# Updating the sample matrix states of an mLSTM mixer half a sample at a time, spread over the later input tiles

## The edit

The 8 samples become 16 halves (two heads each), in an order in which the first two heads' halves come first. PE turns the value rows of heads 0 and 1 after tile 10 and those of heads 2 and 3 after tile 16; each group is stored by itself and broadcast by halves (256 KB per transfer) into eight places, each of which is used twice. Ten halves are updated by ACT and DVE between input tiles 16 and 21, one beside each of the output tiles 0 to 3, and one each beside output tiles 4 and 5. Nothing is left beside output tile 6 or behind the LayerNorm. The stores of the prompt's final states take other places in POOL's queue.

```diff
+HALVES = [(0, 0, 0), (1, 0, 1), (2, 0, 2), (3, 0, 3), (4, 0, 2), (5, 0, 3), (0, 1, 0), (1, 1, 1), (2, 1, 4), (3, 1, 5), (4, 1, 6),
+          (5, 1, 7), (6, 0, 0), (7, 0, 1), (6, 1, 4), (7, 1, 5)]
+NHALF = len(HALVES)
...
-        vb1 = [qkf[:, 0:D], qkf[:, D:2 * D], vtokf[:, 0:D], vtokf[:, D:2 * D], arena[:, DK_AT:DK_AT + D],
-               arena[:, DK_AT + D:DK_AT + 2 * D], ogf[:, 0:D], ogf[:, D:2 * D]]
+        half_rows = [ucsg[:, 0:512], ucsg[:, 512:1024], ogf[:, 4 * N:4 * N + 512], ogf[:, 4 * N + 512:4 * N + 1024],
+                     qkf[:, 0:512], qkf[:, 512:1024], qkf[:, 1024:1536], qkf[:, 1536:2048]]
...
+        vrow1 = [h1[0:NS, 4 + 2 * m:6 + 2 * m, 0:NP_] for m in range(2)]
...
 # PE
             weighted_values(0)
+            sample_value_rows(0)
             projection(T + 11, T + 12, 3)
...
             weighted_values(2)
+            sample_value_rows(1)
             projection(T + 17, T + 18, 3)
...
             projection(T + 20, T + 21, 3)
-            sample_value_rows(0)
-            sample_value_rows(1)
             head_square(1)
...
 # ACT
-            def scaled_states(b):
-
-                for h in range(MH):
-                    own.start(A_(Cs[:, h, b, :], Cs[:, h, b, :], ACT.Copy, scale=fwb[:, h, 1, b:b + 1]))
-                own.wait()
-                act.nop().then_inc(kv_ready, 1)
+            def take_sample_values1(m):
+
+                own.settle(A_(vrow1[m], see(act, ("vs1", m))[0:NS, :].rearrange("p (j n) -> p j n", j=2), ACT.Copy))
+                act.nop().then_inc(freed(("vs1", m)), 1)
+                act.nop().then_inc(vrow1_ready, 1)
+
+            def scaled_states(first, last):
+
+                for b, m, _ in HALVES[first:last]:
+                    act.wait_ge(psum_ready, J[("ns", b // 2)] + 1)
+                    for h in range(2 * m, 2 * m + 2):
+                        own.start(A_(Cs[:, h, b, :], Cs[:, h, b, :], ACT.Copy, scale=fwb[:, h, 1, b:b + 1]))
+                    own.wait()
+                    act.nop().then_inc(kv_ready, 1)
...
             size_of_sum(2)
+            take_sample_values1(1)
+            scaled_states(0, 2)
             round_tile(TIN1 + 17 + NSPLIT)
...
             squares(1)
+            scaled_states(2, 4)
             round_tile(TIN1 + 18 + NSPLIT)
...
             take_final_state(2)
+            scaled_states(4, 6)
             round_tile(TIN1 + 19 + NSPLIT)
...
             size_of_sum(3)
+            scaled_states(6, 8)
             round_tile(TIN1 + 20 + NSPLIT)
+            act.wait_ge(cnew_ready, 6)
             take_gate1(4)
...
             head_scale(1)
+            scaled_states(8, 10)
             round_tile(TIN1 + 21 + NSPLIT)
...
-            scaled_states(0)
             for i in range(NSPLIT):
                 round_tile(TOUT1 + NSPLIT + i)
-                scaled_states(i + 1)
+                scaled_states(10 + i, 11 + i)
                 if i >= 2:
                     square(2, i)
...
-            for b in range(NSPLIT + 1, NS):
-                scaled_states(b)
-                square(2, b - 1)
+            scaled_states(14, NHALF)
+            for k in range(4, KD - 1):
+                square(2, k)
...
 # DVE
+                if h >= 2:
+                    dve.wait_ge(vrow1_stored, 16 * (h - 1))
                 own.settle(V.tensor_tensor(h1[:, 2 * h:2 * h + 2, 0:NP_],
...
+            def new_states(first, last):
+
+                for k in range(first, last):
+                    b, m, slot = HALVES[k]
+                    dve.wait_ge(half_loaded[slot], 16 * (1 + [s for _, _, s in HALVES[:k]].count(slot)))
+                    dve.wait_ge(kv_ready, k + 1)
+                    for i, h in enumerate(range(2 * m, 2 * m + 2)):
+                        own.start(V.scalar_tensor_tensor(out=Cs[:, h, b, :], in0=half_rows[slot][:, i * MDV:(i + 1) * MDV],
+                                                         scalar=ki[:, h, b:b + 1], in1=Cs[:, h, b, :], op0=ALU.mult, op1=ALU.add))
                     own.wait()
                     dve.nop().then_inc(cnew_ready, 1)
...
             normed1(0)
+            new_states(0, 2)
             tile(17)
...
             centre(1)
+            new_states(2, 4)
             tile(18)
...
             tile(19)
+            new_states(4, 6)
             quotient(3)
             tile(20)
             normed1(1)
+            new_states(6, 8)
             take_state_products(2)
             tile(21)
+            new_states(8, 10)
             centre(2)
...
             for k in range(NSPLIT):
-                out_tile(2, k, g=TOUT1 + NSPLIT + k, state=(k // 2, 2 * (k % 2), 2))
-            for k in range(NSPLIT, KD - 1):
-                out_tile(2, k, state=(k - 2, 0, MH))
+                out_tile(2, k, g=TOUT1 + NSPLIT + k, states=(10 + k, 11 + k))
+            out_tile(2, 4, states=(14, 15))
+            out_tile(2, 5, states=(15, 16))
+            out_tile(2, 6)
             out_tile(2, 7)
             layernorm(2)
-            for b in range(5, NS):
-                new_sample_state(b, 0, MH)
...
 # POOL's queue
+            def load_half(k):
+
+                b, m, slot = HALVES[k]
+                pool.wait_ge(vrow1_stored, 16 * (m + 1))
+                used = [i for i in range(k) if HALVES[i][2] == slot]
+                if used:
+                    pool.wait_ge(cnew_ready, used[-1] + 1)
+                pool.dma_start(half_rows[slot], bc(vrows[b:b + 1, m * 512:(m + 1) * 512], [P, 512])).then_inc(half_loaded[slot], 16)
+
+            store_sample_values(0)
+            store_final_state(0)
+            pool.wait_ge(qk_ready, KD)
+            for k in range(4):
+                load_half(k)
+            store_final_state(1)
+            store_sample_values(1)
+            for k in range(4, 6):
+                load_half(k)
...
+            for k in range(6, 8):
+                load_half(k)
+            store_final_state(2)
+            pool.wait_ge(psum_ready, J[("ns", 3)] + 1)
+            for k in range(8, 14):
+                load_half(k)
+            store_final_state(3)
+            for k in range(14, NHALF):
+                load_half(k)
+            pool.wait_ge(cnew_ready, NHALF)
             pool.dma_start(A["o_Cs"], state[:, 0:8192]).then_inc(stored, 16)
```

More of the change, by code:

```diff
@@ L264, in decoder_step @@
         sg = ucsg[:, 3 * N:5 * N].rearrange("p (a n) -> p a n", a=2)
-        vrow1 = ucsg[0:NS, 0:D]
         qkf = region(KD * N)
@@ L374, in decoder_step @@
         kw_ready, h1_ready, dabs_ready = sem("kw_ready"), sem("h1_ready"), sem("dabs_ready")
-        vrow1_ready, vrow1_stored, vb1_loaded = sem("vrow1_ready"), sem("vrow1_stored"), [sem(f"vb1_loaded{b}") for b in range(NS)]
+        vrow1_ready, vrow1_stored, half_loaded = sem("vrow1_ready"), sem("vrow1_stored"), [sem(f"half_loaded{i}") for i in range(8)]
         qn_ready, kv_ready, cnew_ready = sem("qn_ready"), sem("kv_ready"), sem("cnew_ready")
@@ L1114, in sample_value_rows @@
             def sample_value_rows(m):
+                for i in range(4):
+                    wait_taken(pe, ("y", V1 + 4 * m + i))
                 out = job(("vs1", m))
@@ L1822, in _ @@
             size_of_sum(0)
+            take_sample_values1(0)
             round_tile(TIN1 + 11 + NSPLIT)
@@ L1915, in _ @@
             wait_layer1_stored(act)
-            act.wait_ge(cnew_ready, NS)
+            act.wait_ge(cnew_ready, NHALF)
             for t, (t0, n) in enumerate(TT):
@@ L2347, in layernorm, with out_tile @@
                     rest_of_x(n, 7)
-            def out_tile(n, k, g=None, state=None):
+            def out_tile(n, k, g=None, states=None):
                 if k < 2:
@@ L2360, in out_tile @@
                     rest_of_tiles(g, g + 1)
-                if state is not None:
-                    new_sample_state(*state)
+                if states is not None:
+                    new_states(*states)
                 if k == 5:
@@ L2973, in _, with store_final_state, store_sample_values @@
                 pool.dma_start(A["o_m"], rows[:, 4, NP_ - 1:N]).then_inc(stored1, 16)
-            for h in range(MH - 1):
+            def store_final_state(h):
                 pool.wait_ge(cout_ready, h + 1)
                 pool.dma_start(A["o_Cp"][:, h], Cout[:, h % 2, :]).then_inc(cp_stored[h], 16)
+            def store_sample_values(m):
+                pool.wait_ge(vrow1_ready, m + 1)
+                pool.dma_start(vrows[:, m * 512:(m + 1) * 512].rearrange("b (j n) -> b j n", j=2), vrow1[m]).then_inc(vrow1_stored, 16)
@@ L2990, in _ @@
-            pool.wait_ge(cnew_ready, NS)
+            for k in range(6, 8):
[8 more added lines that the diff above has]
+            pool.wait_ge(cnew_ready, NHALF)
             pool.dma_start(A["o_Cs"], state[:, 0:8192]).then_inc(stored, 16)
```

## What the kernel has to compute

```python
w_c = jnp.exp(b[:, -1] + m - m_new)
w_s = jnp.exp(b[:, -1:, :] - b + ic - m_new[:, None, :])
C_new = w_c[..., None, None] * C + jnp.einsum('bsh,bshk,bshv->bhkv', w_s, kc, vc)
...
y = jax.nn.sigmoid(o_pre) * h.reshape(bsz, L, ML_HEADS * ML_DV)
return y.astype(x.dtype) @ w_out, C_new, ...
# then x = LayerNorm(ALPHA * x + mix), and a top-2-of-8 mixture of experts
```

## Baseline

| | before |
|---|---|
| median of 3 runs | 1532.3 us (1531.07 to 1532.77) |
| time of the profiled execution | 1534.19 us |
| its span in the profile | 1532.4 us |
| PE / DVE / ACT / POOL busy | 97% / 83% / 72% / 3% |
| mean DMA rate | 302 GB/s |
| chain that ended last | PE 88%, DVE 5%, ACT 3%, issue 2%, DMA 1% |

### Profiler output for the unedited kernel

One profiled execution on the slowest core, in us unless ns is written; L12 is line 12 of the kernel. 1 busy time (PEld: TensorE's weight loads), 2 busy tenths in 40 slices (PEclk: granted clock), 3 DMA queues, 4 the chain that ended last, 5 costly groups with the idle time before them and its releaser, 6 DMA issues.

```text
span 1532.4 us, 24167 instructions
## 1 busy us (share of the span) xinstructions
PE 1493.4 (97%) x8496; PEld 1294.1 (84%) x8496; DVE 1267.6 (83%) x1538; ACT 1106.3 (72%) x1399; POOL 43.4 (3%) x66
## 2 busy tenths in 40 slices
PE   8999999999899899999999999999999999999997
PEld 8889899998788778888888888888888888888886
DVE  5646766756856879999999999999999999999997
ACT  6447644445756668788788788888788788788886
POOL 1000000000001000000000000000000000000000
PEclk9999999999999999999999999999999999999999
DMA  9342755673544369999999999999999999999992
GB/s 367 139 149 88 219 189 176 223 274 116 220 148 184 128 249 364 403 377 385 375 385 382 362 394 384 369 378 382 372 385 376 378 387 366 382 377 368 405 374 95
DMA packets 57172, 462.54 MB, mean 302 GB/s; under 512 B 7320, under 2 KB 7568, under 8 KB 25104
## 3 DMA queue, kind: packets, MB, share of 16 engines
q1 hardware_dynamic: 49344, 425.38, 71.7%
q0 software_dynamic: 5840, 26.91, 5.4%
q10 hardware_dynamic: 1920, 9.35, 1.6%
HBM read 446.24 MB, written 16.98 MB: 302 GB/s over the span
## 4 chain that ended last, share of the span: by engine, by line
PE 88%; DVE 5%; ACT 3%; issue 2%; DMA 1%; SPq 0%; DVEq 0%; ACTq 0%; POOL 0%
PE bank L620 27%; PE bank L621 26%; PE bank L622 26%; PE bank L1309 2%; DVE wlo L2708 1%; DMA ring<-in_w_moe 1%; ACT whi L1424 1%; DVE wlo L2013 1%; PE bank L778 1%; DMA m<-in_m 0%; PE bank L615 0%; DVE arena L2431 0%; ACT X L1626 0%; ACT high L1625 0%; PE bank L1270 0%
## 5 line engine op out<-in xcount | busy, mean ns | idle before, releaser
L2708 DVE TENSOR_TENSOR wlo<-ring,whi 128x1024 fp32r<-128x1024 f32 x672 | 804.8, 1222 | 64.7 <-ACT whi L1910 28.3
L1910 ACT ACTIVATE whi<-ring 128x1024 fp32r<-128x1024 f32 x672 | 711.4, 1065 | 164.9 <-PE bank L622 158.5
L620 PE MATMUL bank<-whi,high 128*128 128x512 f32 x1344 | 530.8, 395 | 1.1 <-DVE low L2800 0.8
L622 PE MATMUL bank<-whi,low 128*128 128x512 f32 x1344 | 524.0, 390 | 0.0
L621 PE MATMUL bank<-wlo,high 128*128 128x512 f32 x1344 | 523.4, 389 | 0.0
L620 PEld LDWEIGHTS bank<-whi,high 128*128 128x128 f32 x1344 | 252.5, 188 | 53.4 <-DVE wlo L2708 2.2
L622 PEld LDWEIGHTS bank<-whi,low 128*128 128x128 f32 x1344 | 252.3, 188 | 53.5
L621 PEld LDWEIGHTS bank<-wlo,high 128*128 128x128 f32 x1344 | 252.6, 188 | 49.8
L620 PE MATMUL bank<-high,whi 128*128 128x264 f32 x928 | 271.4, 292 | 7.8 <-issue 3.5
L621 PE MATMUL bank<-low,whi 128*128 128x264 f32 x928 | 265.5, 286 | 0.0
L622 PE MATMUL bank<-high,wlo 128*128 128x264 f32 x928 | 265.2, 286 | 0.0
(11 more groups left out here) (415 smaller groups left out, 1047.6 us busy)
## 6 DMA issues: line engine op xcount, KB each, us to landing
ring<-in_w_moe SPq DMA_DIRECT2D x224, 1536.0 KB, 8.6
ring<-in_w_in SPq DMA_DIRECT2D x24, 1024.0 KB, 5.0
ring<-in_w SPq DMA_DIRECT2D x22, 1024.0 KB, 4.8
ring<-in_w SPq DMA_DIRECT2D x7, 1536.0 KB, 7.6
ring<-in_w_out SPq DMA_DIRECT2D x4, 1536.0 KB, 6.8
state<-in_state ACTq DMA_DIRECT2D x1, 4096.0 KB, 14.4
arena<-vrows POOLq DMA_DIRECT2D x8, 512.0 KB, 5.8
o_Cs<-state POOLq DMA_DIRECT2D x1, 4096.0 KB, 12.5
```

What stands on the lines that cost most here:

```text
L620: pe.matmul(out, xh, wh, start=start, stop=False)
L622: return pe.matmul(out, xl, wh, start=False, stop=stop)
L1910: A_(whi[:, g % NSPLIT, :], ring[:, s % RING, (g % 3) * D:(g % 3 + 1) * D], ACT.Copy).then_inc(whi_ready, 1)
L2708: V.tensor_tensor(wlo[:, g % NSPLIT, :], ring[:, s % RING, (g % 3) * D:(g % 3 + 1) * D], whi[:, g % NSPLIT, :].bitcast(F32), ALU.subtract) ...
```

## Measured

Change in run time: +0.26%.

| | before | after |
|---|---|---|
| median | 1532.37 us (9 runs, 1531.07 to 1535.21) | 1537.48 us (9 runs, 1535.22 to 1539.94) |
| ratio | | 1.0026, interval 1.0017 to 1.0034 |
| span of the profiled execution | 1532.4 us | 1535.7 us |

The changed kernel is slower. The span divides at three events that both traces have: the state products of samples 4 and 5 (PE, tile 15, ahead of all ten early halves), the last low parts of the output projection's input (DVE), and the variance of the LayerNorm (DVE).

The account below looks back on a forecast made before the run. PE was taken to set the pace except in two gaps that DVE makes. From 1532.3 us, 4.6 us of gain was subtracted and 0.3 us for local waits added: 1528.0 us, range 1524.0 to 1531.5 us.

Parts of the forecast that it names:

- The step that failed: Input tiles 16 to 21: ten added halves, some 9 us each on ACT and DVE, fit; 0.3 us for local waits.
- The strongest way to a slower kernel: Five places: DVE waits for broadcasts or ACT's scaling, PE starves some 2 us each, 10 us, 1537.7 us; chance of slower 0.08.
- 4.6 us of gain: Last output tile, LayerNorm's sums and router: about 1.6, another 1.7 and 1.3 us saved from waits for DVE.
- The gain before the LayerNorm: Output projection's end: L2251 about 1.6 us earlier; updates at 525.77 vanish ahead of the LayerNorm's sums, another 1.7 us.
- The gap before the last output tile: PE stands 3.50 us there; halving the updates beside output tiles 4 and 5 shrinks it by about 1.6 us.
- the profile's "issue": Before the last output tile: PE's 3.50 us wait is really for the semaphore raised by DVE's late L2251.
- The gain behind the LayerNorm: Router: DVE's 6 us of updates go, but only PE's wait for L2727 is counted, 1.3 us.

## Afterwards

### Why the prediction was wrong

The forecast was 1528.0 us, faster; measured were 1537.48 us against 1532.37, slower by 5.1 us. The main cause: the ten early halves, done two at a time at five places between input tiles 16 and 21, stand in ACT's and DVE's program order ahead of steps of the mixer's recurrence that PE waits for, and PE stood 8.9 us in three new waits, the longest 5.4 us, before the means of the samples' outputs. With the arithmetic of these ten halves left out, and everything else of the change kept, the kernel took 1526.36 us; with the same work done, nine of the ten halves still in that stretch, but where the engines stood idle, 1527.17 us.

- The step that failed: "They fit in the mean, and the weight parts are made four tiles ahead; I take 0.3 us for local waits." The ten halves were taken to fit because ACT and DVE were busy for only about 0.6 of the time; no row stood behind the 0.3 us. The stretch that holds them took 62.67 us in place of 50.70, so the term measured 12.0 us. That the work fits in the mean was true, as the 1527.17 us show. What was overlooked is that the mean doesn't decide. The lead of four tiles belongs to the weight parts only. The recurrence's own steps had little: in the trace before, the turned values of head 3 were done 1.8 us, the quotient of head 3 4.5 us and the samples' outputs 0.1 us before PE needed them. Each of them waits behind whatever stands before it on its engine. The scalings of two halves hold ACT for about 1.9 us and their additions DVE for 2.0 us; DVE also stood 4.40 us, in place of 2.37, for one rounding that ACT did late.
- Both engines have a part in it. With DVE's ten additions left out the kernel took 1532.65 us, with ACT's ten scalings left out 1533.80 us, in place of 1537.48. Moving the scalings of ACT's first eight halves alone into the gaps gave 1535.03 us, moving DVE's additions alone 1538.52 us, no better than the change, with 11.6 us in which DVE waited for scalings.
- Not one bad place. With the last of the five pairs of halves alone moved into gaps the kernel took 1535.90 us; with that pair alone left in its place, and the others in gaps, 1533.26 us.
- Beside the waits, the clock. From 490 to 500 us the granted clock of PE was 1.00 before and 0.64 after. The windows of the kernel before and then of the changed one (length, busy us of PE, PE's weight loads, DVE, ACT and POOL with their instructions, granted clock, DMA share, GB/s):

```profile
490.00:500.00 10.00, 9.12 (x64) 8.42 (x64) 7.05 (x19) 7.86 (x21) 0.00 (x0) 1.00 0.93 379
```

```profile
490.00:500.00 10.00, 4.60 (x18) 3.85 (x17) 7.45 (x20) 3.17 (x7) 2.16 (x4) 0.64 0.41 119
```

  In windows of 2 us it is 0.68 from 492 to 494 us, while PE stands, and 0.50 from 494 to 502 us: PE comes out of its wait at 1.2 instead of 2.4 GHz. By the timeline of PE the sixteen products of the means took 5.1 us from the first start to the next tile (496.19 to 501.33); with the work in the gaps they took 2.6 us (489.27 to 491.91). With some 0.7 us on the tile behind, that is about the rest of the 12.0 us: 8.9 + 2.5 + 0.7 = 12.1.

```profile
496.19 2.93 PE L618 MATMUL bank<-R,con 128*128 128x32 f32 x8 [5.40 <-DVEq L2565]
498.92 1.91 PE L618 MATMUL bank<-SQ,con 128*128 128x256 f32 x4
500.62 0.90 PE L618 MATMUL bank<-arena,con 128*128 128x32 f32 x4
```

- The strongest way to a slower kernel was named: DVE waits in order for broadcasts or for ACT's scalings and starves PE for some 2 us at each of five places, 1537.7 us. That this nearly met the time is luck: 10 us of loss were counted against 12.0 measured, and 4.6 us of gain against 6.6. Its mechanism was half right. The starving is there, but the broadcasts have no part in it (without the arithmetic, but with all broadcasts, 1526.36 us), DVE waited only 2.0 us in all for scalings, ACT's scalings delayed the turned values and a rounding too, and PE's waits came in three places of 2.1, 1.4 and 5.4 us. The chance of 0.08 given to it was far too low for a term about which only a busy share was known.
- The gain before the LayerNorm was right: fewer updates ahead of the last output tile (1.6 us) and none ahead of the LayerNorm's sums (1.7 us), together 3.3 us, measured 1.8 and 1.6, together 3.4 us. From 520 to 530 us the granted clock was 0.83 before, while the changed kernel has 1.00 from 520 to 540 us; whether that has a part in the second term isn't shown. The gap before the last output tile fell from 3.50 to 1.65 us, and that the profile's "issue" there is DVE's semaphore was right too: with DVE's instruction that raises this semaphore two output tiles earlier, in the version with the work in the gaps, it vanished.
- The gain behind the LayerNorm was too small: 1.3 us was counted, PE's wait in the router alone. With the additions behind the LayerNorm left out of the kernel before, it became 3.2 us faster (ratio 0.9979, 0.9970 to 0.9988). PE's wait is gone there, the sixteen dummy products behind the ranks take 2.20 instead of 2.80 us, and the first gather of the experts' rows 5.61 instead of 6.54 us. From 550 to 560 us the granted clock was 0.83 before and is 1.00 in this run, so most of the rest is the clock.

The Trainium skill's page "PSUM — Partial Sum Buffer" (section "Engine vs sequencer instructions") says that the queues of ScalarE and VectorE are strictly first in, first out. The trace agrees: with the additions of two halves before it, DVE's quotient of head 3 started at 481.81, 0.22 us behind them.

### What to carry to other kernels

An engine that is busy for 0.6 of a stretch has room for more work only in the gaps where it waits: look up each gap in its timeline, with its length and what ends it, and put the work right before an instruction that waits anyway, not behind one that was late. Check every piece for what stands behind it in program order and whether another engine waits for that; where two engines pass work to each other, move both sides together. In this kernel such an order brought 1527.17 us (ratio 0.9959, 0.9946 to 0.9973), better than both versions, with the same work done.

The Trainium skill's page "Perfetto Trace Analysis" (section "Optimization Strategy") advises to find the gaps between slices on the engine that one is optimizing, and the semaphore behind each. Here that reading, done on ACT and DVE, which were not the limit, moved the time from 1537.48 to 1527.17 us.

### What was not expected of the hardware

A wait of PE can cost more than its length. Behind 5.4 us of standing, the four products of 128x256 took 1.91 us, against 1.03 us in the version with the work in the gaps, with the granted clock at 0.64 in that window; behind the router's wait of only 1.30 us in the kernel before, which ended at 546.24, the granted clock of 550 to 560 us was 0.83 (0.50 from 552 to 554 us), and the gather lost 0.9 us:

```profile
550.00:560.00 10.00, 9.15 (x68) 9.07 (x67) 8.41 (x25) 6.38 (x7) 0.00 (x0) 0.83 0.97 381
```

Not every wait does this: behind the waits of 2.1 and 1.4 us in the changed kernel's mixer, of 1.65 us before its last output tile, and of 2.48 us there in the version with the work in the gaps, the windows of 10 us stay at 1.00 (470 to 490 and 530 to 550 us, and 520 to 540 us). The length of the wait alone doesn't tell them apart; what does isn't shown here.

The Trainium skill's page "TensorE: Matmul & The Clock Gate" (section "What's actually happening") says that the array's clock is gated by how busy TensorE has been. The two windows agree, with 0.64 and 0.83 granted behind a wait.
